# A gated convolution's projection: low parts taken from a PSUM copy, the convolution in PSUM, two units as plain products

**Profile.** How to read it: one execution, slowest core, us unless ns; L and a number is a source line. 1 busy time by engine, 2 the same in 40 slices (tenths; PEclk the granted TensorE clock), 3 DMA queues, 4 the chain that set the end, 5 groups by cost and what they waited for, 6 DMA issues and landing times. The chain is left out here.

```text
span 2733.8 us, 39474 instructions
## 1 busy us (share of the span) xinstructions
PE 2510.3 (92%) x14192; PEld 2273.1 (83%) x14192; DVE 1787.5 (65%) x2904; ACT 1007.4 (37%) x2362; POOL 1141.6 (42%) x930
## 2 busy tenths in 40 slices
PE   4888798879898997999999999999999999899997
PEld 4888798878887775877799999999898899788885
DVE  8899999999996443321145454534466666687884
ACT  3433433333334553211010000000565556666662
POOL 6798889887772221111122222223322122234332
PEclk8999999989999998999999999999999999999998
DMA  4334253334345654468344546464777656545441
GB/s 146 127 134 143 96 191 137 113 117 148 124 148 186 182 176 143 151 203 239 109 104 106 129 105 136 96 136 119 254 246 232 232 177 197 202 143 172 159 148 64
DMA packets 272612, 421.58 MB, mean 154 GB/s; under 512 B 77880, under 2 KB 189264, under 8 KB 265280
## 3 DMA queue, kind: packets, MB, share of 16 engines
q1 hardware_dynamic: 268320, 375.48, 44.3%
q10 hardware_dynamic: 4128, 44.00, 4.9%
HBM read 299.76 MB, written 163.68 MB: 170 GB/s over the span
## 5 line engine op out<-in xcount | busy, mean ns | idle before, releaser
L484 PE MATMUL a_pair<-a_t_hi,a_w_hi 128*128 128x342 f32 (+1 forms) x896 | 300.8, 336 | 105.4 <-DVE a_w_lo L717 58.7
L1555 PE MATMUL p_pair<-p_ht_hi,p_q_hi 128*128 128x416 f32 (+1 forms) x960 | 335.9, 350 | 1.0 <-DVE p_turned L1689 1.0
L1556 PE MATMUL p_pair<-p_ht_lo,p_q_hi 128*128 128x416 f32 (+1 forms) x960 | 335.7, 350 | 0.0
L1557 PE MATMUL p_pair<-p_ht_hi,p_q_lo 128*128 128x416 f32 (+1 forms) x960 | 334.4, 348 | 0.0
L1748 POOL TENSOR_TENSOR p_q_out<-p_q_out,p_turned 128x416 f32<-128x416 f32 (+1 forms) x120 | 142.1, 1200 | 398.1 <-DVE p_turned L1689 325.8
L486 PE MATMUL a_pair<-a_t_hi,a_w_lo 128*128 128x342 f32 (+1 forms) x896 | 293.1, 327 | 0.0
L485 PE MATMUL a_pair<-a_t_lo,a_w_hi 128*128 128x342 f32 (+1 forms) x896 | 292.8, 327 | 0.0
L484 PEld LDWEIGHTS a_pair<-a_t_hi,a_w_hi 128*128 128x128 f32 x896 | 175.0, 195 | 125.8 <-issue 54.1
L1687 DVE TENSOR_TENSOR p_q_out<-p_pair,p_table 128x416 f32<-128x416 f32 (+1 forms) x120 | 93.0, 775 | 284.8 <-PE p_pair L1557 152.4
L2911 POOL TENSOR_TENSOR g_qt_lo<-g_q_raw,g_qt_hi 128x1024 fp32r<-128x1024 f32 x48 | 114.7, 2390 | 346.8 <-ACT g_qt_hi L2440 268.8
L566 ACT ACTIVATE a_w_hi<-a_w_sum 128x512 fp32r<-128x512 f32 x192 | 116.4, 625 | 322.0 <-POOL a_w_sum L317 321.9
(11 more groups left out here) (263 smaller groups left out, 7074.1 us busy)
## 6 DMA issues: line engine op xcount, KB each, us to landing
a_w_raw<-a_w_in SPq DMA_DIRECT2D x48, 1024.0 KB, 4.8
out_cache_kv_g_sample<-cache_kv_g ACTq DMA_DIRECT2D x40, 684.0 KB, 4.5
p_table<-rope_columns SPq DMA_DIRECT2D x60, 416.0 KB, 3.2
scratch_q_tiles<-p_q_out SPq DMA_DIRECT2D x48, 512.0 KB, 5.9
g_q_raw<-scratch_q_tiles SPq DMA_DIRECT2D x48, 512.0 KB, 4.4
scratch_partial<-g_parts SPq DMA_DIRECT2D x32, 520.0 KB, 5.2
g_parts<-scratch_partial SPq DMA_DIRECT2D x32, 520.0 KB, 4.9
g_rows_hi<-scratch_ht_tiles SPq DMA_DIRECT2D x29, 512.0 KB, 6.0
```

Of the source, the lines that this page charges most:

```text
L484: nc.tensor.matmul(out, hi[:, k, :], th, start=k == 0, stop=False)
L1555: nc.tensor.matmul(out, hi, ht_hi[:, k, cols], start=(k == 0), stop=False)
L1556: nc.tensor.matmul(out, hi, ht_lo[:, k, cols], start=False, stop=False)
L1557: last = nc.tensor.matmul(out, lo, ht_hi[:, k, cols], start=False, stop=(k == KT - 1))
```

**Old kernel.**

| what | value |
|---|---|
| time, median of 3 runs | 2739.89 us (2738.45 to 2741.97) |
| profiled execution, its own time | 2735.53 us |
| span of the profile | 2733.8 us |
| TensorE (PE) busy | 2510.3 us, 92% |
| VectorE (DVE) busy | 1787.5 us, 65% |
| ScalarE (ACT) busy | 1007.4 us, 37% |
| GpSimd (POOL) busy | 1141.6 us, 42% |

**Computes.**

```python
def conv_layer(x, past, g_pre, w_in, w_conv, w_out, g_post):
    T = x.shape[1]
    h = rms_norm(x, g_pre)
    b_gate, c_gate, u_in, z = jnp.split(h @ w_in, 4, axis=-1)
    u = c_gate * u_in
    up = jnp.concatenate([past.astype(u.dtype), u], axis=1)
    y = b_gate * causal_short_conv(up, w_conv, T)
    out = (y * jax.nn.silu(z)) @ w_out
    return x + rms_norm(out, g_post), up[:, -(CONV_W - 1):]
```

**Patch.**

1. ScalarE writes the rounded high part of each weight a second time, into one of two PSUM banks, and the low part is taken against that copy, all of them by VectorE; GpSimd takes none any more.
2. The convolution's result lies in PSUM, in the banks that held the mean squares, which share them now. The products have four banks instead of six.
3. The first two units are made as eight plain block products (two for each output block, accumulated in PSUM) and need no weight sums.
4. In passes two and three the tokens are scaled by the reciprocal root ahead of the products, so that no gate is scaled behind them, and the last product `y * silu(z)` goes from VectorE to GpSimd. Tokens' squares, scales and sums are reordered for that.

```diff
-    BANKS = 6
-    POOL_LOW = (2, 5)
+    BANKS = 4
+    DIRECT = 2
+    WEIGHTS = 4 * DIRECT + STEPS * (TOTAL - DIRECT)
...
-        conv = sb("a_conved", [P, WIDE])
...
-        mean = ctx.enter_context(nc.psum_tensor("a_mean", [P, 2, BANK], F32))
+        conv = ctx.enter_context(nc.psum_tensor("a_conved", [P, 2, BANK], F32))
...
+            def finish(n):
+                p, i, half = unit(n)
+                m = n // 2
+                y = y_buf[m % 2][:, 0:2 * HALF[p]]
+                pool.wait_ge(s_yc, m + 1)
+                pool.wait_ge(s_z, m + 1)
+                nc.gpsimd.tensor_tensor(y, y, z_sb[:, 0:2 * HALF[p]], ALU.mult).then_inc(s_y, 1)
...
+            def direct(n, d):
+
+                w = 4 * n + d // 2
+                j = ("b12" if d % 2 else 0) if d < 4 else (6 if d % 2 else 2)
+                pe.wait_ge(s_wlo, w + 1)
...
+                if n > 0 and d < 4:
+                    pe.wait_ge(s_ev, 4 * (n - 1) + d + 1)
+                out, slot = bank(d, 0), 4 if j == "b12" else j
+                hi, lo = w_hi[w % RING], w_lo[w % RING]
+                for k in range(KH):
+                    th, tl = t_hi[slot][:, k, 0:HALF[0]], t_lo[slot][:, k, 0:HALF[0]]
+                    nc.tensor.matmul(out, hi[:, k, :], th, start=d < 4 and k == 0, stop=False)
+                    nc.tensor.matmul(out, hi[:, k, :], tl, start=False, stop=False)
+                    last = nc.tensor.matmul(out, lo[:, k, :], th, start=False, stop=d >= 4 and k == KH - 1)
+                last.then_inc(s_step, 1)
...
+                if w >= RING:
+                    act.wait_ge(s_step, last_use(w - RING) + 1)
+                nc.scalar.activation(flat(w_hi[w % RING]), weight_source(w), ACT.Copy).then_inc(s_whi, 1)
+                if w >= 2:
+                    act.wait_ge(s_wlo, w - 1)
+                nc.scalar.activation(square[:, BANK * (w % 2):BANK * (w % 2 + 1)].bitcast(F32R), weight_source(w),
+                                     ACT.Copy).then_inc(s_wcopy, 1)
...
+            def scale_tokens(p, k):
+
+                kh, k4 = divmod(k, KH)
+                dve.wait_ge(s_newton, newtons(p) + 4)
+                dve.wait_ge(s_sq, 4 * p + 4)
+                out = x[:, kh, k4, 0:2 * HALF[p]]
+                nc.vector.scalar_tensor_tensor(out=out, in0=out, scalar=col_all[:, k, 19:20],
+                                               in1=quarter(scales[p % 2], p, 0), op0=ALU.mult,
+                                               op1=ALU.mult).then_inc(s_scaled, 1)
...
-            def weight_lo(e):
-                if e >= STEPS * TOTAL or e % STEPS in POOL_LOW:
-                    return
-                dve.wait_ge(s_whi, e + 1)
-                nc.vector.tensor_tensor(flat(w_lo[e % RING]), weight_source(e), flat(w_hi[e % RING]).bitcast(F32),
+            def weight_lo(w):
+
+                dve.wait_ge(s_wcopy, w + 1)
+                dve.wait_ge(s_whi, w + 1)
+                copied = square[:, BANK * (w % 2):BANK * (w % 2 + 1)]
+                nc.vector.tensor_tensor(flat(w_lo[w % RING]), weight_source(w), copied,
                                         ALU.subtract).then_inc(s_wlo, 1)
...
+            def evacuate_direct(n, d):
+
+                h = HALF[0]
+                dve.wait_ge(s_step, step_base(n) + 4 + d + 1)
+                dst = (first_gate, second_gate)[d // 2](n, d % 2)
+                nc.vector.tensor_copy(dst, bank(d, 0)).then_inc(s_ev, 1)
...
-                out = conv[:, 0:count]
-                nc.vector.scalar_tensor_tensor(out=out, in0=u_sb[:, 1:1 + count], scalar=col_all[:, i, 17:18], in1=out,
+                out = conv[:, :, 0:h]
+                nc.vector.scalar_tensor_tensor(out=out, in0=spread(u_sb, p, 1), scalar=col_all[:, i, 17:18], in1=out,
                                                op0=ALU.mult, op1=ALU.add).then_inc(s_tap1, 1)
...
-                nc.vector.tensor_tensor(y, y, conv[:, 0:w], ALU.mult).then_inc(s_yc, 1)
+                nc.vector.tensor_tensor(y, y, conv[:, :, 0:h], ALU.mult).then_inc(s_yc, 1)
...
-                        if j == 0:
+                        if j == 0 and n <= UNITS:
                             scale_z(n - 1)
                         if j == 1:
                             gate(n - 1)
-                        if j == 3:
+                        if j == 3 and n <= UNITS:
                             finish(n - 1)
...
+                    if ahead and u in (11, 12) and j in (2, 3, 5, 6):
+                        scale_tokens(p + 1, 4 * (u - 11) + (2, 3, 5, 6).index(j))
```

More of the change, by code:

```diff
@@ L179, in conv_phases, with steps, step_base, weight_base @@
         s_moved = sem("a_cache_moved")
+        def steps(n):
+            return 8 if n < DIRECT else STEPS
+        def step_base(n):
+            return 8 * min(n, DIRECT) + STEPS * max(n - DIRECT, 0)
+        def weight_base(n):
+            return 4 * min(n, DIRECT) + STEPS * max(n - DIRECT, 0)
+        def evacuations(n):
+            return 4 * min(n, DIRECT) + 6 * max(n - DIRECT, 0)
+        def weight(w):
+            return divmod(w, 4) if w < 4 * DIRECT else (DIRECT + (w - 4 * DIRECT) // STEPS, (w - 4 * DIRECT) % STEPS)
+        def first_use(w):
+            n, j = weight(w)
+            return step_base(n) + (2 * j if n < DIRECT else j)
+        def last_use(w):
+            n, j = weight(w)
+            return step_base(n) + (2 * j + 1 if n < DIRECT else j)
+        def newtons(p):
+            return (0, 5, 9, 13)[p]
         after = conv_output_programs(nc, x_prompt, x_sample, y_t, w_out, norm_post, h_rows, hn_rows, place, at,
-                                     [pair[:].rearrange("p a b -> p (a b)") for pair in x2], square, eps, s_ev, 6 * (TOTAL - 1))
+                                     [pair[:].rearrange("p a b -> p (a b)") for pair in x2[::-1]], square, eps,
+                                     s_ev, evacuations(TOTAL - 1))
         block = ctx.enter_context(nc.Block())
@@ L186, in unit, with bank, product_of @@
             return n // UNITS, n % UNITS // 2, n % 2
[L188 to L206, removed]
+        def bank(t, p):
+            return x2[t % BANKS // 2][:, t % 2, 0:HALF[p]]
+        def product_of(n, j):
+            return STEPS * (n - DIRECT) + j
         def halves(p, n):
@@ L263, in _ @@
             for n in range(TOTAL):
-                if n % UNITS == 1 and n // UNITS + 1 < PASSES:
+                if n % UNITS == (2 if n < UNITS else 1) and n // UNITS + 1 < PASSES:
                     p = n // UNITS + 1
@@ L340, in token_sum3 @@
             def token_sum3(p, k):
-                for c in (k, 2 + k):
-                    pool.wait_ge(s_scaled, 8 * p + 2 * c + 2)
+                pool.wait_ge(s_scaled, 8 * p + 8)
                 dst = two(x[:, 0], p, k, 1)
@@ L403, in _ @@
             add_squares(0, 1)
[L404 to L408, removed]
             add_squares(0, 2)
+            add_squares(0, 3)
+            fold_squares(0)
             for k in range(2):
@@ L429, in _ @@
                         token_lo(p, 6, k)
-                if n > 2 and half == 0:
-                    scale_silu(n - 1)
-                if n + 1 < TOTAL:
+                if sums_ahead:
                     weight_sum(n + 1, 2)
-                    weight_lo(n + 1, 2)
                     weight_sum(n + 1, 3)
+                if n > 0 and half == 0:
+                    if n <= UNITS:
+                        scale_silu(n - 1)
+                    else:
+                        finish(n - 1)
                 if n == 1:
@@ L444, in _ @@
                     fold_squares(p + 1)
-                if ahead and u == 8:
+                if ahead and u == 10:
+                    for k in range(4):
+                        newton(p + 1, k)
+                if ahead and u == 13:
                     for k in range(2):
                         token_sum3(p + 1, k)
-                if ahead and u == 9:
                     for k in range(2):
                         token_sum2(p + 1, k)
-                if ahead and u == 10:
+                if ahead and u == 14:
                     for k in range(2):
                         token_sum1(p + 1, k)
-                if ahead and u in (12, 13):
-                    for k in ((0, 1, 2), (3, 4))[u - 12]:
-                        newton(p + 1, k)
                 if ahead and u == UNITS - 1:
@@ L461, in _ @@
                         token_sum4(p + 1, k)
[L462 removed]
+            finish(TOTAL - 1)
             after.adds(pool)
@@ L466, in _ @@
         def _(pe):
+            def direct(n, d):
+                w = 4 * n + d // 2
+                j = ("b12" if d % 2 else 0) if d < 4 else (6 if d % 2 else 2)
+                pe.wait_ge(s_wlo, w + 1)
+                if n == 0 and j == "b12":
+                    pe.wait_ge(s_b12, 2)
+                elif n == 0:
+                    pe.wait_ge(s_t[j], 2)
+                if n > 0 and d < 4:
[8 more added lines that the diff above has]
+                last.then_inc(s_step, 1)
             def step(n, j):
```

(143 more changed lines are left out.)

268 lines of the change are left out of this document (124 added, 144 removed).

**Predicted.** VectorE was taken to bound the input projection, with TensorE's 149.4 us idle time all that could be won: 95 us closing, less 4 us for added matmuls, about 90 us, so 2739.9 - 90 = 2650 us, between 2622 and 2690.

**After the run.** The kernel now needs 5.5% less time.

The changed kernel takes 2588.38 us (median of 4 runs, 2584.08 to 2589.75), the kernel before beside it 2739.17 us: a ratio of 0.9446, 95% interval 0.943 to 0.9462, 150.8 us less. The span of the profile fell from 2733.8 to 2582.0 us.

What follows compares the result with a forecast made beforehand.

Steps and rivals of the forecast that it cites:

- VectorE is the limit: In the convolution layer's input projection, roughly the first 830 us, VectorE limits: busy 195.24 of 200 us between 200 and 400 us.
- TensorE becomes the limit: In the input projection, VectorE nets some 145 us less work, so TensorE limits, with pass one close to balance.
- The price of a low part: VectorE's weight low parts: 1165 ns from SBUF becomes about 753 ns with one PSUM operand; 330 cost 248 us, 240 about 280.
- VectorE's balance: In the input projection, VectorE's work falls by some 145 us net over all parts of the change.
- The two scalings of gates: In passes two and three, scaling the tokens instead removes two VectorE scalings, 28.9 + 25.9 us.
- the convolution's two taps: On VectorE, the two taps with the convolution in PSUM save together about as much as the gate's 29 us.
- The token scalings: In passes two and three, moving the last product to GpSimd about pays for 16 new token scalings.
- The idle time of 149.4 us is all that can be won: TensorE's idle time ahead of the input projection's products, 105.4 + 44.0 us, mostly for VectorE's low parts, caps the gain.
- the 0.97 of one stretch: Granted clock between 200 and 400 us of the input projection, given as already 0.97.
- Two thirds of the idle time will close: In the input projection, 95 us of TensorE's idle time closes; start, pass changes and four banks instead of six keep the rest.
- The two more product steps: In the input projection, two more product steps add 24 matmuls at 0.168 us, 4 us.
- The strongest way to lose: ScalarE's in-order copies, tied through two PSUM buffers, stall TensorE 0.2 us on each of 330 products: 66 us, ending near 2810.

**Why the prediction was right in direction and too small in size.**

**The main cause.** VectorE's low parts of the weights no longer wait for GpSimd. In the kernel before, this operation took 0.68 us when GpSimd was idle and ended about 0.55 us after GpSimd's running operation otherwise; its median was 1.34 us. With the high part read from a copy in PSUM it takes 0.667 to 0.689 us, whether GpSimd works or not. The kernel before with this copy alone, all low parts on VectorE, took 2609.23 us, which is 127.8 of the 150.8 us gained. With the copy only for the low parts that VectorE made already, and GpSimd's own left where they were, it took 2628.65 us, 114.6 us less than before. With all low parts moved to VectorE but read from SBUF it took 2729.73 us, 13.5 us less. And the changed kernel with only that operand put back to SBUF took 2651.95 us, 63.6 us more. The prediction does not name this wait: it has the direction right, but not the reason.

**"VectorE is the limit" and "TensorE becomes the limit": right.** VectorE was busy for 812.7 of 847.0 us of the stage, and is for 552.2 of 697.0 us now. In the last pass of the kernel before, units took 13.6 and 17.2 us in turn; in the changed kernel a unit there takes 13.2 us, which is its 84 matmuls at 157 ns each, one behind the other.

**The price of a low part: half right.** The prediction scaled a read with one PSUM operand by width, from 503 ns at 342 columns to 753 ns at 512; it measured 675 ns. By these two widths (502 and 675 ns) a column costs about 1 ns and some 154 ns do not grow with the width, an estimate that a scaling by width leaves out. It took the mean of 1165 ns between SBUF tiles for a price, where it was a price of 0.68 us and a wait. It had 280 us become 248 us; the traces show 287.4 us becoming 222.9 us, 64.5 us won for 32.

**VectorE's balance: mis-sized, 145 us foretold, 260 us measured.** The two scalings of gates that fell away (54.8 us) and the gate, the product with the convolution's result (51.8 to 20.6 us), came as foretold. The low parts gave 32 us more, the convolution's two taps 39 us for 29. The token scalings cost 16.2 us, about half of what the last product had cost (30.6 us), where the prediction had the two cancel. Not in the sum at all: the small copies of two columns for the convolution's edge, which had waited for GpSimd too, fell from 50.8 to 22.0 us. The rest, some 28 us, is spread over smaller groups.

**"The idle time of 149.4 us is all that can be won": this step failed.** The prediction added up 95 us of TensorE's idle time less 4 us for two more product steps, and had TensorE's busy time as fixed beside that. TensorE's idle time ahead of the products fell by 111.8 us, its other time without work by 4.6 us. But its busy time fell as well, by 33.6 us with 24 matmuls more. With the 4 us that the sum had put on top, that is 38 of the 61 us by which the sum fell short; the larger share of the idle time is 17 us, the other time without work 5 us. Three things stand behind the busy time.

First, the clock. The granted clock was at its lower level (1.2 of 2.4 GHz) for 58.0 us in 11 stretches up to the stage's last product before, and for 13.7 us in four after. Two of the three 20 us slices of the stage in which it was lowest before show how little TensorE worked there (its 12.19 and 12.68 us of work come first, the clock of 0.74 and 0.69 stands third from the end):

```profile
320.00:340.00 20.00, 12.19 (x55) 11.93 (x56) 19.97 (x20) 6.71 (x12) 13.59 (x9) 0.74 0.25 89
...
580.00:600.00 20.00, 12.68 (x52) 12.16 (x53) 19.97 (x19) 8.26 (x14) 13.73 (x8) 0.69 0.10 35
```

152 matmuls before were followed by the next after about 0.286 us, where 0.157 us is usual, and 56 after: about 12 us won. The prediction had set the clock aside with the 0.97 of one stretch.

Second, the matmul behind the first one of a burst. Some 117 matmuls before were followed by the next only after another 0.2 to 0.33 us, most of them the first behind a gap, and 28 after: about 8 us won.

Third, the last matmul ahead of a wait. In the profile it is busy for 0.32 us, where the next one starts after 0.157 us when they come in a row. There were 115 gaps of over 0.33 us between starts before and 22 after: about 15 us.

So idle time cost more than itself. These are sums from the two traces; no run changed one of the three alone.

**"Two thirds of the idle time will close": too careful.** Three quarters closed. The prediction kept 50 us back for the start, the changes of pass and four banks for six. The start kept 14.0 us, the first two units' other wait 3.3 us, and all waits of the seven-product form, for banks and at the changes of pass, come to 20.3 us.

**The two more product steps: right.** 24 matmuls at about 0.16 us, 4 us.

**The strongest way to lose, TensorE held up by ScalarE's copies: did not come.** The copies, tied to VectorE through two PSUM banks, make ScalarE busy for 482 of 697 us. VectorE waited for them for 24.6 us, but behind the start no wait of TensorE in the stage ends with a low part of a weight or with ScalarE.

**What the other parts give.** Beside the 127.8 us of the copies alone there are about 21 us left for them. 12.8 us of that are there when the third unit starts (69.3 us with the copies alone, 56.5 us in the changed kernel); the plain products of the first two units and the start rearranged with them lie there, but the plain form was not undone by itself, so what it gives is read from traces and not shown. With the convolution's result put back into SBUF the changed kernel took 2606.57 us, 18.2 us more, 15 us of it in pass one, where VectorE is at 90%. With the scales put back behind the products it took 2598.89 us, about 10 us more, hardly beyond the spread. These add up to more than 21 us; that the parts relieve the same engine, so that each is worth more when another is missing, is likely but not shown.

**What to carry to other kernels.**

Before a mean duration goes into a sum, look at its spread: 671 ns at the least, 1341 ns at the median and 3617 ns at the most was a wait inside an operation, and the trace shows for whom when its ends are laid beside the other engine's. Where VectorE and GpSimd both work between SBUF tiles all the time, one operand moved to PSUM can be worth a copy on an engine that has room: here 330 copies on ScalarE of about 0.59 us each. And TensorE's idle time can be worth more than its length: here 116.4 us less of it came with 33.6 us less busy time.

**What was not expected of the hardware.**

A copy of two columns was no small thing beside a busy GpSimd: VectorE's copies of the convolution's edge took 1258 ns at the median before, 157 ns at the least, and still 526 ns after. The copies back behave alike. Of the 24 copies to `a_halo_kept` before, 23 started more than 0.1 us before the end of a running GpSimd operation and ended 21 to 30 ns after it; the one that did not took 157 ns.

```profile
L809 DVE COPY a_halo_kept<-a_u x24: 157/1258/1268, 89.4 to 834.3; 128x2 f32<-128x2 f32 x24
L797 DVE COPY a_u<-a_halo_kept x16: 1252/1360/1364, 345.5 to 831.3; 128x2 f32<-128x2 f32 x16
```

```profile
L895 DVE COPY a_halo_kept<-a_u x24: 153/526/1636, 71.8 to 687.3; 128x2 f32<-128x2 f32 x24
L878 DVE COPY a_u<-a_halo_kept x16: 381/392/1172, 280.5 to 682.8; 128x2 f32<-128x2 f32 x16
```

And GpSimd pays as well: its sums of weight blocks, the same operation each time, had a mean of 1601 ns (median 1735) before, 1377 ns (1297) in the changed kernel and 1618 ns (1736) in that kernel with the low parts read from SBUF.
